# Gate projection of a gated linear attention computed as 16 extra columns of the token-major v unit

### Which function is being tuned?

```python
IN_SPLITS = (256, 256, 256, 256,        # retention: rq, rk, rv, rg
             512, 512, 512,             # differential attention: dq, dk, dv
             128, 128, 256, 16, 256)    # gated linear attention: gq, gk, gv, ga, gr
for l in range(DEPTH):                  # 2
    h = rms_norm_2(x, norm1_g[l]) * (1.0 + sc1) + sh1
    (rq, rk, rv, rg, dq, dk_, dv_, gq, gk, gv, ga, gr) = split_cols(h @ w_in[l], IN_SPLITS)
    ...
    log_a = jax.nn.log_sigmoid(ga @ gla_w_a2[l] + gla_b_a[l]) / GLA_TAU
    out_g = rms_norm_2(gated_linear_attention(heads(gq, 4), heads(gk, 4), heads(gv, 4),
                                              heads(log_a, 4)), gla_norm_g[l]) * jax.nn.silu(heads(gr, 4))
    mixed = jnp.concatenate([out_r, out_d, out_g], axis=-1)
    x = x + gt1 * (mixed @ w_out[l])
    h2 = rms_norm_2(x, norm2_g[l]) * (1.0 + sc2) + sh2
    idx, gates = route(h2, router_w, router_b)
    x = x + gt2 * moe(h2, idx, gates, w_gate[l], w_up[l], w_down[l])   # 32 experts, top 2
```

### What does the change do?

`w_in`'s columns are reordered so that the first slab holds `gv` and `ga`, the second `gq`, `gk` and `gr`. Units 0 and 1 are now the two token tiles of `gv` with `ga` as 16 more moving columns. ScalarE copies the 16 columns and the 256 of `gv` out of each; TensorE turns the two 128x16 pieces of `ga` into 16 partitions, a quarter into unit 2, and ScalarE copies them out; the logits come halfway into unit 2, which keeps its place. Unit 3 is `gr`, feature-major. Semaphores `c_exp` and `cond_ready` are folded into others to make room for `g_rows`.

```diff
+    ga_rows = tmp_b[:, S:S + NT * 16].rearrange("p (r f) -> p r f", r=NT)
...
-                first_half(0)
-                sc.activation(ga[0:16, :], bank(0)[0:16, 0:S], ACT.Copy).then_inc(win_read, 1)
-                second_half(0)
-                sc.activation(gates[:, 2:4, :], chunks(1, 2), ACT.Copy).then_inc(win_read, 1)
-                act.wait_ge(g_logit, lay + 1)
+                for r, ready in enumerate((first_half, second_half)):
+                    ready(0)
+                    sc.activation(ga_rows[:, r, :], bank(r)[:, 256:272], ACT.Copy)
+                    sc.activation(gv[:, r, :], bank(r)[:, 0:256], ACT.Copy).then_inc(win_read, 1)
+                act.wait_ge(g_logit, lay * 2 + 1)
+                sc.activation(ga[0:16, :], bank(4)[0:16, 0:S], ACT.Copy).then_inc(g_rows, 1)
+                act.wait_ge(g_logit, lay * 2 + 2)
                 own.step(sc.activation(log_t, bank(5)[:, 0:S], ACT.Abs))
...
                 second_half(1)
-                sc.activation(gv, bank(1).rearrange("p (r f) -> p r f", r=NT), ACT.Copy).then_inc(win_read, 1)
+                sc.activation(gates[:, 2:4, :], chunks(1, 2), ACT.Copy).then_inc(win_read, 1)
...
-                act.wait_ge(win_read, lay * 14 + 2)
+                act.wait_ge(win_read, lay * 14 + 4)
                 sigmoid_exp(gate_g, gates[:, 2:4, :].rearrange("p k t -> p (k t)"))
...
-                    if i == 0:
+                    if i < 2:
                         w = wcols(at + WIN, WIN_COLS[0][1])
                         for k in range(KD):
-                            if k % 2 == 0:
+                            if i == 0 and k % 2 == 0:
                                 pe.wait_ge(h_ready, lay * 4 + (4 * FIRST_NORM + k // 2 + 1))
-                            e = te.matmul(bank(0)[0:16, 0:S], w[:, k, 0:16], h3[:, k, :], start=(k == 0),
+                            e = te.matmul(bank(i)[:, 0:272], h3[:, k, i * P:(i + 1) * P], w[:, k, :], start=(k == 0),
                                           stop=(k == KD - 1))
-                    elif i == 1:
-                        e = features(0, chunks(1, 2), 2, WIN_COLS[0][1], 16)
                     elif i == 2:
-                        e = features(1, chunks(0, 2), 2, 512, 0)
+                        w = wcols(at + WIN + 1)
+                        for j in range(2):
+                            for n, k in enumerate(SUM_ORDER):
+                                if (j, n) == (0, 4):
+                                    turn_ga()
+                                elif (j, n) == (1, 0):
+                                    gate_logits()
+                                e = te.matmul(chunks(0, 2)[:, j, :], w[:, k, P * j:P * j + P], h3[:, k, :],
+                                              start=(n == 0), stop=(n == KD - 1))
                     elif i == 3:
-                        for r in range(NT):
-                            e = rows(s, r, bank(1)[:, 256 * r:256 * r + 256], 256, 256)
+                        e = features(1, chunks(1, 2), 2, 512, 256)
...
+                def turn_ga():
+
+                    pe.wait_ge(win_read, lay * 14 + 2)
+                    for r in range(NT):
+                        e = te.transpose(bank(4)[0:16, r * P:(r + 1) * P], ga_rows[:, r, :], com("ident"))
+                    e.then_inc(g_logit, 1)
+
+                def gate_logits():
+
+                    pe.wait_ge(g_rows, lay + 1)
+                    pe.wait_ge(const2_in, lay * 16 + 48)
+                    for r in range(NT):
+                        out = bank(5)[:, r * P:(r + 1) * P]
+                        te.matmul(out, ga[0:16, r * P:(r + 1) * P], cont("wa2")[0:16], start=True, stop=False)
+                        e = te.matmul(out, com("ones")[0:1, :], cont("ba")[0:1], start=False, stop=True)
+                    e.then_inc(g_logit, 1)
...
                 unit(0)
                 unit(1)
-                pe.wait_ge(win_read, lay * 14 + 1)
-                pe.wait_ge(const2_in, lay * 16 + 48)
-                for r in range(NT):
-                    out = bank(5)[:, r * P:(r + 1) * P]
-                    te.matmul(out, ga[0:16, r * P:(r + 1) * P], cont("wa2")[0:16], start=True, stop=False)
-                    e = te.matmul(out, com("ones")[0:1, :], cont("ba")[0:1], start=False, stop=True)
-                e.then_inc(g_logit, 1)
                 unit(2)
...
+    w_in = i["w_in_2"]
+    w_in = np.concatenate([w_in[:, :, 0:2816], w_in[:, :, 3088:3344], w_in[:, :, 2816:3088]], 2)
```

More of the change, by code:

```diff
@@ L608, in program @@
     c_copied, u_ready, y_ready = sem("c_copied"), sem("u_ready"), sem("y_ready")
-    angle_ready, sin_ready, c_exp, cond_ready, mod_done = [sem(n) for n in (
-        "angle_ready", "sin_ready", "c_exp", "cond_ready", "mod_done")]
+    angle_ready, sin_ready, mod_done = [sem(n) for n in (
+        "angle_ready", "sin_ready", "mod_done")]
     mod_landed = [sem(f"mod_landed_{i}") for i in range(2)]
@@ L622, in program @@
         sem(n) for n in ("o_squared", "o_summed", "o_root", "mix_ready")]
-    g_logit, g_log, g_la, g_cum, g_copied, g_diff, g_dexp, g_keys, g_level, g_picked, g_acopy, g_out = [
-        sem("g_" + n) for n in ("logit", "log", "la", "cum", "copied", "diff", "dexp", "keys", "level", "picked",
-                                "acopy", "out")]
+    g_logit, g_log, g_la, g_cum, g_copied, g_diff, g_dexp, g_keys, g_level, g_picked, g_acopy, g_out, \
+        g_rows = [sem("g_" + n) for n in ("logit", "log", "la", "cum", "copied", "diff", "dexp", "keys", "level", "picked",
+                                         "acopy", "out", "rows")]
     t_router, t_shift, t_logits, t_copied, t_turned, t_score, t_exp, t_rows, t_rows_copied, t_mask, t_ranks, t_gates, \
@@ L815, in _ @@
         act.wait_ge(consts_in, 32)
-        sc.activation(small[:, 16:24], cond, ACT.Exp, scale=-1.0).then_inc(c_exp, 1)
+        sc.activation(small[:, 16:24], cond, ACT.Exp, scale=-1.0).then_inc(lam_exp, 1)
         def root(dst, src, scale, eps, ready):
@@ L1265, in _ @@
         dve.wait_ge(consts_in, 32)
-        dve.wait_ge(c_exp, 1)
+        dve.wait_ge(lam_exp, 1)
         own.step(ve.tensor_scalar(small[:, 16:24], small[:, 16:24], 1.0, None, ALU.add))
@@ L1293, in rotary_angles @@
         def rotary_angles():
-            ve.memset(zeros, 0.0).then_inc(cond_ready, 1)
+            ve.memset(zeros, 0.0).then_inc(held, 1)
             dve.wait_ge(const2_in, 48)
@@ L1377, in layer_scales @@
                                     small[:, 25:26]).then_inc(lam_ready, 1)
-            dve.wait_ge(lam_exp, l + 1)
+            dve.wait_ge(lam_exp, l + 2)
             own.step(ve.tensor_tensor(small[:, 28:29], small[:, 27:28], small[:, 26:27], ALU.subtract))
@@ L3034 @@
         "a_wqkv": i["a_wqkv"][0].reshape(KD, P, GROUPS_A, 3, KD, P).transpose(4, 3, 1, 0, 2, 5).reshape(KD, 3, P, -1), "a_wo": i["a_wo"], "b_win": i["b_win"], "b_wout": i["b_wout"],
-        "mlp_w1": i["mlp_w1"], "mlp_w2": i["mlp_w2"], "w_mod": i["w_mod_2"], "w_in": i["w_in_2"],
+        "mlp_w1": i["mlp_w1"], "mlp_w2": i["mlp_w2"], "w_mod": i["w_mod_2"], "w_in": w_in,
         "w_out": i["w_out_2"], "w_gate": i["w_gate_2"], "w_up": i["w_up_2"], "w_down": i["w_down_2"],
```

### What did one profiled run look like?

The page is one execution under the profiler, slowest core; times in us unless marked ns, Lnnn a source line. Parts: engine busy times, 40 slices in busy tenths (PEclk is TensorE's granted clock), DMA queues, the critical chain, the costliest instruction groups (busy, mean ns, idle before and its releaser), DMA issues.

```text
span 2155.1 us, 25253 instructions
## 1 busy us (share of the span) xinstructions
PE 2045.5 (95%) x10442; PEld 1309.5 (61%) x10442; DVE 917.8 (43%) x1862; ACT 308.9 (14%) x645; POOL 0.2 (0%) x4
## 2 busy tenths in 40 slices
PE   8999999999999999999999999888999999998788
PEld 5677778999888899766734333333657634333233
DVE  4555653788222688445443222222265432222212
ACT  1232331000100000123211000000224101000000
POOL 0000000000000000000000000000000000000000
PEclk9999999999999999999999999999999999999999
DMA  7333445689435689442689999999934699999997
GB/s 305 137 118 127 152 161 190 249 314 345 162 137 183 227 313 325 163 156 98 247 345 405 428 427 426 428 428 427 382 121 174 243 400 404 428 426 427 427 428 324
DMA packets 117868, 625.46 MB, mean 290 GB/s; under 512 B 5760, under 2 KB 8448, under 8 KB 85632
## 3 DMA queue, kind: packets, MB, share of 16 engines
q1 hardware_dynamic: 116752, 619.06, 72.4%
q10 hardware_dynamic: 1008, 4.87, 0.6%
HBM read 622.86 MB, written 1.05 MB: 289 GB/s over the span
## 4 chain that ended last, share of the span: by engine, by line
PE 79%; DMA 16%; DVE 3%; ACT 1%; issue 1%; SPq 0%; DVEq 0%
PE ps L2778 14%; PE ps L2188 10%; PE ps L2255 8%; PE ps L2151 8%; PE ps L2214 7%; PE ps L2816 6%; PE ps L2461 5%; DMA ring<-in_w_up 5%; DMA spare<-in_w_gate 4%; DMA spare<-in_w_down 4%; DMA spare<-in_w_up 4%; PE ps L2454 3%; PE ps L2269 3%; PE ps L2611 2%; PE ps L2343 1%; PE ps L2753 1%
## 5 line engine op out<-in xcount | busy, mean ns | idle before, releaser
L2778 PE MATMUL ps<-ring,work_rows 128*64 128x512 f32 x1248 | 450.5, 614 | 28.8 <-DMA ring<-in_w_up 12.6
L2778 PE MATMUL ps<-arena,work_rows 128*64 128x512 f32 x584 | 264.7, 606 | 27.1 <-DMA ring<-in_w_up 15.5
L2778 PEld LDWEIGHTS ps<-ring,work_rows 128*64 128x64 f32 x1248 | 140.5, 141 | 227.7 <-issue 224.5
L2188 PE MATMUL ps<-arena,ring 128*128 128x256 f32 x1024 | 224.7, 379 | 0.0
L2816 PE MATMUL ps<-ring,arena 128*64 128x512 f32 x608 | 214.5, 607 | 9.8 <-DMA ring<-in_w_down 5.3
L2188 PEld LDWEIGHTS ps<-arena,ring 128*128 128x128 f32 x1024 | 192.7, 189 | 27.4
L2255 PE MATMUL ps<-ring,work_rows 128*128 128x384 f32 x544 | 185.0, 495 | 2.8 <-DMA ring<-in_a_wqkv 2.8
L2151 PE MATMUL ps<-work_rows,ring 128*128 128x256 f32 x640 | 142.1, 383 | 3.6 <-ACT work_rows L849 2.4
L2255 PEld LDWEIGHTS ps<-ring,work_rows 128*128 128x128 f32 x544 | 102.4, 193 | 69.8 <-DMA ring<-in_a_wqkv 3.5
L2778 PEld LDWEIGHTS ps<-arena,work_rows 128*64 128x64 f32 x584 | 78.8, 139 | 101.3 <-issue 96.5
L2151 PEld LDWEIGHTS ps<-work_rows,ring 128*128 128x128 f32 x640 | 122.1, 192 | 22.0 <-issue 3.1
(11 more groups left out here) (392 smaller groups left out, 2346.9 us busy)
## 6 DMA issues: line engine op xcount, KB each, us to landing
ring<-in_mlp_w SPq DMA_DIRECT2D x32, 2048.0 KB, 13.1
ring<-in_w_up SPq DMA_DIRECT2D x32, 2048.0 KB, 34.8
ring<-in_w_gate SPq DMA_DIRECT2D x28, 2048.0 KB, 34.3
arena<-in_w_mod SPq DMA_DIRECT2D x24, 2048.0 KB, 8.0
ring<-in_w_down SPq DMA_DIRECT2D x24, 2048.0 KB, 36.6
arena<-in_w_gate SPq DMA_DIRECT2D x20, 2048.0 KB, 26.4
ring<-in_a_wqkv SPq DMA_DIRECT2D x24, 1536.0 KB, 6.6
arena<-in_w_down SPq DMA_DIRECT2D x18, 2048.0 KB, 28.2
```

The lines of the kernel that those rows point to most:

```text
L2188: e = te.matmul(chunks(0, 8)[:, o, :], w[:, k, 128 * o:128 * o + 128], u3[j % 3][:, k, :], start=(start and k == 0 and o % 2 == 0), stop=F ...
L2778: e = te.matmul(bank(b)[SB * h:SB * h + SB], xs(k, col, SB), slabs.chunk(m + h, k), start=(k == 0), stop=(k == KD - 1), skip_group_check=True)
```

### How fast was the old version?

| | |
|---|---|
| time, median of 3 runs | 2156.72 us (2153.21 to 2157.02) |
| profiled execution: time, span | 2156.92 us, 2155.1 us |
| TensorE matmul busy | 2045.5 us, 95% of the span |
| VectorE, ScalarE busy | 917.8 us (43%), 308.9 us (14%) |
| mean granted TensorE clock | 0.987 |
| chain that ended last | PE 79%, DMA 16%, DVE 3%, ACT 1%, issue 1% |
| HBM traffic | 289 GB/s over the span |

### Faster or slower?

New time over old: 0.9968, so close to no change.

| | before | after |
|---|---|---|
| time, median | 2154.81 us, 8 runs (2151.82 to 2157.02) | 2146.72 us, 8 runs (2144.63 to 2150.03) |
| ratio | | 0.9968, 95% interval 0.9958 to 0.9978 |
| profiled execution: time, span | 2156.92 us, 2155.1 us | 2145.56 us, 2143.8 us |
| TensorE matmul busy | 2045.5 us | 2038.7 us |
| chain that ended last | PE 79%, DMA 16% | PE 78%, DMA 17% |

The ratio says 6.9 us (4.7 to 9.1 us) of 2154.81 us. Applied to the median of the first three runs, 2156.72 us, it gives 2149.8 us, inside the range that was given (2147.5 to 2156.0 us); the median itself, 2146.72 us, lies 0.8 us under it.

The account below looks back on a forecast made before the run. TensorE, busy without a gap, was taken to bound the input-projection stages. Per layer 10.80 us removed, 7.65 and 0.3 us added, net about 2.85 us; two layers, 5.7 us off 2156.7 us, 2151.0 us; predicted 2151.2 us, range 2147.5 to 2156.0 us.

Parts of the forecast that it names:

- The two v units with the 16 columns: Token-major units, 272 moving columns, per layer: first paced by ScalarE's deliveries, about 3.95 us, second 3.7 us, 7.65 us in all.
- Turns and switching: Added on TensorE per layer: two transposes at 0.11 us each and a little switching, 0.3 us.
- The unit of the other gate (`gr`): Input projection of each layer: only changes place and form, with no time put on it.
- The new waits are covered: Turn: a quarter unit (1.8 us) before it, another behind; after the logits, half a unit, 3.55 us, against 3.1 to 3.2 us.
- The logarithm: ScalarE and VectorE work after the gate logits, beside half a unit: 0.3 to 0.4 us of slack, the thinnest place.
- The stretch in which the experts' weights saturate the DMA engines moves with the units: DMA 0.99 busy at 1750 to 1800 us, 0.42 between 1565 and 1600 us: starts after the changed units, should move along.
- The slower case: Moved phase makes weight transfers on the chain (345 us) 2.5% longer, plus 8.6 us, giving 2159.6 us; chance of slower 0.07.

### Why the prediction of 2151.2 us was right in mechanism and a little short in size

The main cause: each layer's TensorE lost a pass of eight products that it had run for 16 output rows alone. It was 3.89 us on the chain of waits, and was replaced by 16 more moving columns in products that run anyway, and by two turns (transposes) of 0.22 us together. The units shrank from 26.54 to 23.47 us in the first layer and from 26.54 to 23.46 us in the second, 6.15 us in all, where the kernel became faster by 0.32% (0.22 to 0.42%), 4.7 to 9.1 us. With the gate pass alone on its own again, and order, logits and semaphores as changed, the units took 26.75 us and the kernel 0.9993 (0.9983 to 1.0003) of the time before: the merge is the gain, the order isn't.

Why the pass was worth removing is seen in its price. In the kernel with the gate pass on its own, 16 records with 16 stationary and 256 moving columns took 3.56 us, 0.222 us each; 32 with 128 stationary columns took 6.91 us, 0.216 us each. An eighth of the output cost the same for each record. The Trainium skill, "TensorE: Matmul & The Clock Gate", section "Back-to-back issue gap", gives the gap of a single product at full clock as the moving columns divided by 2.4 GHz plus 2.5 ns, and says that in a stream of weight loads and products both set the spacing. An estimate by that formula is 0.109 us for 256 columns, and the record of 0.216 us is two such gaps within 0.003 us; in these streams a weight load of 16 columns in place of 128 made no record shorter. For 512 columns the section puts the spacing in a stream at about 0.131 us and calls the formula too long; here records of 512 columns took 0.435 us (32 in 13.93 us), two gaps of the formula (0.432 us, an estimate) and not two of 0.131 us, so the measurement decides for the formula.

Point by point:

- **The two v units with the 16 columns, put at 7.65 us (3.95 and 3.7 us).** They took 7.71 us. That the first is paced by ScalarE's four deliveries of the normalised input was right: in a kernel with three passes put between the two units, the first took 4.04 us, which leaves 3.67 us for the second.
- **Turns and switching, put at 0.3 us.** The turns took the 0.22 us expected, and no switching showed: the products behind them ran at 0.216 us a record (1.73 us for 8). This term was 0.08 us too large.
- **The unit of the other gate (`gr`), which "only changes place and form", put at nothing.** This term was mis-sized: it gave 0.20 us per layer. The unit took 7.11 us before (917.83 to 924.94) and 6.91 us after. Before, it followed the pass with 16 stationary columns; after, it follows a full 128x128 product. The timeline of the weight loads of the kernel before shows the difference. Behind the narrow pass:

```profile
917.24 0.10 PEld L2486 LDWEIGHTS ps<-work_rows,ring 128*16 128x16 f32 x1
917.76 0.51 PEld L2454 LDWEIGHTS ps<-work_rows,ring 128*128 128x128 f32 x3 [0.42 <-issue]
```

and behind the cumulative product:

```profile
932.75 0.63 PEld L2628 LDWEIGHTS ps<-arena 128*128 128x128 f32 x4
933.29 0.73 PEld L2461 LDWEIGHTS ps<-ring,work_rows 128*128 128x128 f32 x4
```

  In the first case the load engine idled 0.42 us and the first full load began 0.07 us ahead of the unit (917.76 against 917.83); in the second it ran without a gap and began 0.28 us ahead (933.29 against 933.57). The kernel with the gate pass on its own bears it out: its v unit behind that pass took 3.65 us where a half unit behind a full one took 3.45 us. The same 0.20 us stands behind the gate logits, whose stationary side has 16 rows or one (3.65 us for the half unit behind them, in the changed kernel too), and not behind the two turns, though they have 16 stationary columns. So the width of the stationary side alone does not explain it, and why the load wasn't pulled ahead was not isolated. With the three terms so far, the net is 3.07 us per layer, not 2.85 us.
- **The new waits are covered.** Right. The logarithm had 0.53 us left where 0.3 to 0.4 us was forecast; turn and logits had over a microsecond.
- **The stretch in which the experts' weights saturate the DMA engines moves with the units.** Right within 1 to 2 us, and it was the largest risk. From the second layer's units to the end it took 591.7 us before and after. A load of 10.66 us added in the first layer alone came out as 10.4 us at the second layer's first unit, and the time rose by as much wherever it was added (1.0021 and 1.002 of the time before, against 0.9968 without). The transfers wait for slots that TensorE frees, so they start as much later as it does; the trace agrees: from 1600 to 2100 us of the kernel before, the instruction that issues the loads of the ring slots waited 318.9 us for expert products. The slower case, longer transfers that add 8.6 us, did not occur: the chain gives DMA 17% after and 16% before, but the stretches with the experts did not grow (596.41 and 596.02 us, 591.7 and 591.7 us).

What the prediction had no term for is the granted clock (here as a share of full clock, 2.4 GHz; the lower level is 1.2 GHz). The medians moved by 8.1 us and the ratio says 6.9 us, where the units show 6.15 us; the interval covers all three. The forecast also started from a median of three runs, 1.9 us above that of the eight. The profiled pair differs by 11.3 us, 4.76 us of it ahead of the first changed unit: 3.22 us go with the half clock in the first 28 us (0.90 and 0.67 in two stretches before, 1.00 in both after) and 1.69 us with the half clock around 370 us (0.57 before, 1.00 after), less 0.15 us that came back. A kernel with the change's semaphores and three added passes in the first layer met the half clock in both places (0.92 and 0.57, then 0.62) and reached that unit at 914.27 us, like the kernel before at 913.94 us; with the passes in the second layer it met it in the first place only, and more briefly (0.95 and 0.88, then 1.00), and reached it at 912.06 us.

What stays open is whether the folding of the semaphores makes the half clock rarer, and so gives a part of the 6.9 us. Alone, it measured 0.9994 (0.9985 to 1.0002), but four of its twelve executions were 1.4 to 3.4 us faster than the fastest of 35 executions of the kernel before. Between two kernels that both have it, the gate pass on its own and merged, the time fell by 0.25%, 5.4 us with about 3 us of uncertainty, where the units show 6.56 us.

### What carries over to other kernels?

A product whose stationary side was narrow cost TensorE as much as a full one (0.222 us a record against 0.216 us); if its columns can ride on the moving side of products that run anyway, a pass is saved for a few columns and a cheap turn. Put the turn and what depends on it inside other work, with the ScalarE and VectorE time between them measured from the trace, here 3.1 us against 3.65 us. And before trusting a gain, or doubting it because a later stage is bound by DMA, compare intervals between the same instructions in the two traces: the whole spans differed by almost twice what the change gave.

### What did the runs show of the hardware that was not expected?

A unit of 32 fp32 records took 6.91 us behind a full-width product and 7.10 us behind a run of products with 16 stationary columns; the first full-width weight load then began 0.07 us ahead of the unit and not 0.28 us. Behind the logits, whose stationary side has 16 rows or one, it took 7.11 us, with the same 0.07 us (925.95 against 926.02). Two fp32 turns of 128x16 in a busy stream cost 0.22 us on the chain, and nothing behind them. And the granted clock ahead of the changed units differs between executions of kernels whose TensorE work is the same there: with half-clock parts in the first 28 us and around 370 us the first layer's units began at 913.94 and 914.27 us, with such parts in the first 28 us alone at 912.06 us, with none at 909.18 to 909.40 us.
